# The compressed attention branch of a head as one 128-column step, key selection of the forgetting branch on 128 rows, and four seams in another order

**Trace summary.** How to read it: one execution, slowest core, us unless ns; L and a number is a source line. 1 busy time by engine, 2 the same in 40 slices (tenths; PEclk the granted TensorE clock), 3 DMA queues, 4 the chain that set the end, 5 groups by cost and what they waited for, 6 DMA issues and landing times.

```text
span 2275.2 us, 32804 instructions
## 1 busy us (share of the span) xinstructions
PE 2194.7 (96%) x12843; PEld 1904.2 (84%) x12843; DVE 868.7 (38%) x1296; ACT 751.3 (33%) x1147; POOL 933.0 (41%) x707
## 2 busy tenths in 40 slices
PE   6999999999999999999999999999988899999998
PEld 5888888778788778887887999999988798989887
DVE  3222200676555432223016422222229655565402
ACT  4333312425666533334124422212110333333213
POOL 3444444435321243544444344444434324454442
PEclk9999999999999999999999999999999999999999
DMA  4232222521000122222222222222210012222321
GB/s 157 80 105 92 92 92 92 156 78 56 20 1 2 55 85 92 92 92 92 96 94 85 77 92 89 79 92 92 92 56 1 20 38 78 89 93 92 103 100 57
DMA packets 150639, 178.98 MB, mean 79 GB/s; under 512 B 6950, under 2 KB 140431, under 8 KB 150559
## 3 DMA queue, kind: packets, MB, share of 16 engines
q1 hardware_dynamic: 150395, 177.83, 24.0%
q10 hardware_dynamic: 163, 0.04, 0.0%
HBM read 175.76 MB, written 2.10 MB: 78 GB/s over the span
## 4 chain that ended last, share of the span: by engine, by line
PE 62%; issue 22%; POOL 11%; DVE 3%; SPq 1%; ACT 0%; DMA 0%; POOLq 0%; DVEq 0%; ACTq 0%
PE ps L1677 40%; POOL wlo L623 11%; PE ps L1817 11%; PE ps L2175 3%; PE ps L2198 2%; PE ps L2081 2%; PE ps L2051 1%; PE ps L2067 1%; PE ps L1925 1%; DVE tmp L1115 1%; DVE Ad L1563 0%; PE ps L2077 0%; PE ps L2049 0%; PE ps L2132 0%; DVE Tod L1589 0%
## 5 line engine op out<-in xcount | busy, mean ns | idle before, releaser
L623 POOL TENSOR_TENSOR wlo<-raw,whi 128x512 fp32r<-128x512 f32 x638 | 839.5, 1348 | 1133.9 <-ACT whi L710 1133.8
L1677 PE MATMUL ps<-xh,whi 128*128 128x512 f32 (+2 forms) x2432 | 702.4, 335 | 14.1 <-POOL wlo L623 8.7
L1677 PE MATMUL ps<-xh,wlo 128*128 128x512 f32 (+2 forms) x2432 | 700.0, 334 | 0.0
L1677 PE MATMUL ps<-xl,whi 128*128 128x512 f32 (+2 forms) x2432 | 697.2, 333 | 0.0
L710 ACT ACTIVATE whi<-raw 128x2048 fp32r<-128x2048 f32 x160 | 305.1, 1907 | 780.1 <-PE ps L1677 470.1
L1677 PEld LDWEIGHTS ps<-xh,whi 128*128 128x128 f32 x2432 | 415.0, 189 | 66.5 <-POOL wlo L623 10.2
L1677 PEld LDWEIGHTS ps<-xh,wlo 128*128 128x128 f32 x2432 | 413.5, 189 | 46.9 <-issue 1.9
L1677 PEld LDWEIGHTS ps<-xl,whi 128*128 128x128 f32 x2432 | 413.5, 189 | 45.5
L1817 PE MATMUL ps<-act_h,wlo 128*128 (+1 forms) x528 | 208.6, 395 | 0.0
L1817 PE MATMUL ps<-act_l,whi 128*128 (+1 forms) x528 | 208.6, 395 | 0.0
L1817 PE MATMUL ps<-act_h,whi 128*128 (+1 forms) x528 | 208.6, 395 | 0.0
(11 more groups left out here) (307 smaller groups left out, 2536.1 us busy)
## 6 DMA issues: line engine op xcount, KB each, us to landing
raw<-in_w_in SPq DMA_DIRECT2D x47, 1024.0 KB, 5.1
raw<-in_ffn_wg SPq DMA_DIRECT2D x22, 1024.0 KB, 5.3
raw<-in_ffn_wu SPq DMA_DIRECT2D x22, 1024.0 KB, 5.3
raw<-in_ffn_wd SPq DMA_DIRECT2D x22, 1024.0 KB, 4.9
raw<-in_w_up SPq DMA_DIRECT2D x22, 1024.0 KB, 5.1
raw<-in_w_down SPq DMA_DIRECT2D x11, 1024.0 KB, 4.9
raw<-in_w_out SPq DMA_DIRECT2D x8, 1024.0 KB, 5.0
raw<-in_ple_w_gate SPq DMA_DIRECT2D x4, 1024.0 KB, 4.9
```

The lines of the kernel that those rows point to most:

```text
L623: last = nc.gpsimd.tensor_tensor(wlo[:, slot, d], raw[:, slot, d], whi[:, slot, d].bitcast(F32), ALU.subtract)
L1677: last = mm(ps[:, j * banks + b, 0:n], w[:, k, e * P:(e + 1) * P], x[:, k, c0:c0 + n], start=(k == 0 and q == 0), stop=(k == KD - 1 and q ...
```

**Old kernel.**

- time, median of 3 (lowest to highest): 2279.58 us (2279.15 to 2282.99)
- the profiled execution: time, span: 2277.0 us, 2275.2 us
- TensorE matmul busy, whole span: 2194.7 us (96%)
- VectorE, ScalarE, GpSimd busy: 868.7, 751.3, 933.0 us
- attention loop, 576 to 748 us (172 us): TensorE, weight load, VectorE, ScalarE busy: 165.68, 141.68, 97.75, 115.49 us
- 25 to 40 us: TensorE busy, granted clock: 11.47 of 15 us, 0.83
- 40 to 60 us: TensorE busy, granted clock: 16.21 of 20 us, 0.87
- 569 to 576 us (into the loop): TensorE busy, granted clock: 4.50 of 7 us, 1.00
- 576 to 598 us: TensorE busy, granted clock: 20.58 of 22 us, 0.92
- 748 to 756 us (out of the loop): TensorE busy, granted clock: 3.59 of 8 us, 0.95
- 756 to 775 us: TensorE busy, granted clock: 18.23 of 19 us, 0.84

**Reference program.**

```python
s_c = einsum('bkgqd,bknd->bkgqn', qq, k_cmp) * scale     # 31 compressed keys
p_c = masked_softmax(s_c, m_c) * m_c
o_c = einsum('bkgqn,bknd->bkgqd', p_c, v_cmp)
...                                                       # o_s, o_w: the same with the keys themselves, causal
return gg[..., 0:1] * o_c + gg[..., 1:2] * o_s + gg[..., 2:3] * o_w
# forgetting branch: softmax(q k^T * scale + c_q - c_k, causal) v, with c = cumsum(log sigmoid)
h = h + concat([rmsnorm(o_a), rmsnorm(o_b)]) @ w_out
```

**Patch.** The four compressed steps of a head become one, ahead of its other twelve: the scores of the four query blocks lie beside each other in 128 columns, VectorE takes four maxima and adds them, ScalarE takes one exponential without a sum, VectorE sums, one transpose turns all 128 columns, and one product with block-diagonal values (128 rows, 4 x 64 columns) gives the four outputs, which VectorE weights in one operation. So 128 steps become 104. The two operands of the gate term grow from 40 to 128 rows, with zeros in the new ones. The four seams: the rounding of the second weight unit stands between the roundings of the input on ScalarE; the first FFN's loop stands ahead of the lower bounds on VectorE and ScalarE; the exponential's table is loaded and the gate operands are staged ahead of the attention loop; at the loop's end, half of the last head's squares move into the loop and the root's table is loaded ahead of the rest.

```diff
-FOX = 3
-STEPS = [(n, i, b) for n in range(NH) for i in range(TT) for b in (0, 1, 2, FOX)]
+CMP, FOX = 2, 3
+BRANCHES = (0, 1, FOX)
+STEPS = [step for n in range(NH) for step in [(n, 0, CMP)] + [(n, i, b) for i in range(TT) for b in BRANCHES]]
+PER_HEAD = 1 + len(BRANCHES) * TT
...
-    return s % 12
+    n, i, b = STEPS[s]
+    return len(BRANCHES) * i + BRANCHES.index(b)
...
-        vcmp = at("vcmp", [32, NKV, HD], R2 + 42752)
+        vcmp = at("vcmp", [P, NKV, TT, HD], AR + U_KS * S * 4)
+        cstat = sb("cstat", [P, 4, 2 * TT])
...
-        negsel = at("negsel", [FL0 + NH, 4, P], AR + U_VW * S * 4, F32R)
-        csplit = at("csplit", [FL0 + NH, S], AR + U_VS * S * 4, F32R)
+        negsel = at("negsel", [P, 4, P], AR + U_VW * S * 4, F32R)
+        csplit = at("csplit", [P, S], AR + U_VS * S * 4, F32R)
...
-            hi_one(1)
+                if n == 4:
+                    hi_one(1)
...
+            act.wait_ge(setup, 7)
+            ffn_up(0, W_UP1, ahead=1)
             act.wait_ge(lb_step, 2)
             nc.scalar.activation(lbt[:, 0:2, :], lbt[:, 0:2, :], ACT.Exp).then_inc(lb_exp, 1)
-
-            act.wait_ge(setup, 7)
-            ffn_up(0, W_UP1, ahead=1)
             ffn_down(W_DN1, 3)
...
+            act.wait_ge(vcmp_zero, 1)
+            for i in range(TT):
+                r = slice(32 * i, 32 * i + 32)
+                nc.scalar.activation(vcmp[r, :, i, :], ps[r, SMALL_BANK, HID0 + 64:HID0 + 192].rearrange("p (g d) -> p g d", g=NKV),
+                                     ACT.Copy).then_inc(vcmp_ready, 1)
+            nc.scalar.activation(warm[:, 0:1], epsc[:], ACT.Exp).then_inc(warmed, 1)
...
+            LAST_AT = [SQ0 + TT, SQ0 + TT + 2]
+
+            def last_square(n):
+                head_square(n, NH - 1, NH, SQ_HEADS + 1 + (n // 2 + 1) * len(BRANCHES))
...
+                        if STEPS[s - 3][2] == CMP:
+                            act.wait_ge(csum_done, STEPS[s - 3][0] + 1)
+                    if b == CMP:
+                        nc.scalar.activation(prob[:, s % 3, 0:P], prob[:, s % 3, 0:P], ACT.Exp).then_inc(exp_done, 1)
+                    else:
+                        nc.scalar.activation(prob[:, s % 3, 0:w], ps[:, s % 3, 0:w], ACT.Exp, bias=stat[:, 0, slot(s):slot(s) + 1],
+                                             accum_out=stat[:, 1, slot(s):slot(s) + 1]).then_inc(exp_done, 1)
...
-                if s - SQ0 in range(2 * TT):
-                    head_square(s - SQ0, 0, NH - 1, SQ_HEADS)
+                if s - SQ0 in range(TT):
+                    for half in range(2):
+                        head_square(2 * (s - SQ0) + half, 0, NH - 1, SQ_HEADS)
+                if s in LAST_AT:
+                    for half in range(2):
+                        last_square(2 * LAST_AT.index(s) + half)
...
-                    if b == 2:
-                        nc.scalar.activation(probT[0:32, q % 3, 0, :], ps[0:32, 3 + q % 3, 0:P], ACT.Copy).then_inc(ptev_done, 1)
-                    else:
-                        nc.scalar.activation(probT[:, q % 3, 0:i + 1, :],
-                                             ps[:, 3 + q % 3, 0:(i + 1) * P].rearrange("p (k q) -> p k q", k=i + 1),
-                                             ACT.Copy).then_inc(ptev_done, 1)
-
-            for n in range(2 * TT):
-                head_square(n, NH - 1, NH, 4 * TT * (NH - 1) + (n // 2 + 1) * 4)
+                    nc.scalar.activation(probT[:, q % 3, 0:i + 1, :],
+                                         ps[:, 3 + q % 3, 0:(i + 1) * P].rearrange("p (k q) -> p k q", k=i + 1),
+                                         ACT.Copy).then_inc(ptev_done, 1)
...
+            nc.scalar.activation(warm[:, 1:2], epsc[:], ACT.Sqrt).then_inc(warmed, 1)
+            for n in range(2 * TT - 4, 2 * TT):
+                last_square(n)
...
             keep_spread(0, True)
+            ffn_up(0, W_UP1)
             dve.wait_ge(cols_ready, 3)
...
-            ffn_up(0, W_UP1)
             ffn_down(W_DN1, 0.5, lambda n: rest_of(1, n, xh, xl, "mix_norm", M))
...
+            dve.wait_ge(vtr, 2)
+            nc.vector.tensor_scalar(negsel[:].rearrange("p n q -> p (n q)"), rbs[:, M:T], 0.0, None, ALU.mult).then_inc(fl_v, 1)
+            dve.wait_ge(k_lo, 8)
+            nc.vector.memset(vcmp[:], 0.0).then_inc(vcmp_zero, 1)
+            dve.wait_ge(fl_v, 8)
+            for n in range(4):
+                stage_fox_c(n)
...
+            def weigh(st, c0, c1, g0, gates):
+
+                nc.vector.reciprocal(st[:, 2, c0:c1], st[:, 1, c0:c1]).then_inc(o_step, 1)
+                dve.wait_ge(o_step, o_n[0] + 1)
+                nc.vector.tensor_tensor(st[:, 3, g0:g0 + gates.shape[-1]], st[:, 2, g0:g0 + gates.shape[-1]], gates, ALU.mult).then_inc(o_step, 1)
+                o_n[0] += 2
+                dve.wait_ge(o_step, o_n[0])
...
+                    if b == CMP:
+                        blocks = lambda x: x.rearrange("p (i k) -> p i k", i=TT)
+                        cmax = cstat[:, 0, TT * (n % 2):TT * (n % 2 + 1)]
+                        nc.vector.tensor_reduce(cmax, blocks(ps[:, s % 3, 0:P]), AX_X, ALU.max, negate=True).then_inc(cmax_done, 1)
+                        dve.wait_ge(cmax_done, n + 1)
+                        if s >= 3:
+                            dve.wait_ge(trans_done, s - 2)
+                        nc.vector.tensor_tensor(blocks(prob[:, s % 3, 0:P]), blocks(ps[:, s % 3, 0:P]),
+                                                cmax.unsqueeze(2).to_broadcast([P, TT, 32]), ALU.add).then_inc(nmax_done, 1)
+                    else:
+                        nc.vector.tensor_reduce(stat[:, 0, slot(s):slot(s) + 1], ps[:, s % 3, 0:w], AX_X, ALU.max,
+                                                negate=True).then_inc(nmax_done, 1)
...
+                if 2 <= s < NS + 2 and STEPS[s - 2][2] == CMP:
+                    n = STEPS[s - 2][0]
+                    dve.wait_ge(exp_done, s - 1)
+                    nc.vector.tensor_reduce(cstat[:, 1, TT * (n % 2):TT * (n % 2 + 1)], blocks(prob[:, (s - 2) % 3, 0:P]), AX_X,
+                                            ALU.add).then_inc(csum_done, 1)
                 if s >= LAG_O:
                     q = s - LAG_O
                     n, i, b = STEPS[q]
+                    if b == CMP:
+                        c = TT * (n % 2)
+                        dve.wait_ge(csum_done, n + 1)
+                        weigh(cstat, c, c + TT, c, gsig[:, :, 3 * n + GATE_OF[0]])
+                        dve.wait_ge(pv_done, q + 1)
+                        nc.vector.tensor_tensor(otok[:, :, HD * n:HD * (n + 1)], ps[:, 6 + q % 2, 0:TT * HD].rearrange("p (i d) -> p i d", i=TT),
+                                                cstat[:, 3, c:c + TT].unsqueeze(2).to_broadcast([P, TT, HD]), ALU.mult).then_inc(o_done, 1)
+                        continue
...
+                    c0 = HID0 + 64 + 64 * g
+                    for i in range(TT):
+                        for kt in range(2):
+                            last = mm(ps[32 * i:32 * i + 32, SMALL_BANK, c0:c0 + 64], hid[:, 1, kt, g, :], w2[:, 1, kt, :],
+                                      start=(kt == 0), stop=(kt == 1))
...
+                    if b == CMP:
+                        mm(out_, ident_b[:], cmpneg[:].rearrange("p i k -> p (i k)"), start=True, stop=False, skip_group_check=True)
+                        for t in range(TT):
+                            for x in range(2):
+                                last = mm(out_[:, 32 * t:32 * t + 32], q_[:, e, t * P:(t + 1) * P], kch[:, x, 32 * it:32 * it + 32],
+                                          start=False, stop=(x == 1), skip_group_check=True)
                     else:
                         mm(ps[:, s % 3, w - P:w], ident_b[:], causal[:], start=True, stop=False, skip_group_check=True)
                         keys = [kfox[:, e, x, 0:w] if b == FOX else ksel[:, it, b, x, 0:w] for x in range(2)]
-                    if b == FOX:
-                        mm(out_, negsel[:, n % 4, :], csplit[:, 0:w], start=False, stop=False, skip_group_check=True)
-                    for x in range(2):
-                        last = mm(out_, q_[:, e, i * P:(i + 1) * P], keys[x], start=False, stop=(x == 1), skip_group_check=True)
+                        if b == FOX:
+                            mm(out_, negsel[:, n % 4, :], csplit[:, 0:w], start=False, stop=False, skip_group_check=True)
+                        for x in range(2):
+                            last = mm(out_, q_[:, e, i * P:(i + 1) * P], keys[x], start=False, stop=(x == 1), skip_group_check=True)
...
-                    if b == 2:
-                        last = mm(o[:, 0:HD], probT[0:32, q % 3, 0, :], vcmp[:, n // 4, :], start=True, stop=True)
+                    if b == CMP:
+                        if n == 0:
+                            pe.wait_ge(vcmp_ready, TT)
+                        last = mm(ps[:, 6 + q % 2, 0:TT * HD], probT[:, q % 3, 0, :], vcmp[:, n // 4].rearrange("p i d -> p (i d)"),
```

(65 more changed lines are left out.)

**Forecast.** The prediction took TensorE to bound the kernel in the attention loop, busy 165.68 of 172 us. It summed 19 us (loop), 10 (seams) and 2 (clock) to 31 us, so 2248 us, within 2236 to 2260.

**Effect.** About level: a run takes 0.42% less time than it did.

| | before | after |
|---|---|---|
| median (lowest to highest of 6 runs each) | 2279.24 us (2277.36 to 2282.99) | 2269.19 us (2268.38 to 2270.64) |
| ratio, 95% interval | | 0.9958 (0.9946 to 0.9969) |
| profiled execution: time, span | 2277.0, 2275.2 us | 2269.16, 2267.3 us |
| attention stretch, from the first score product to the first transposed output | 571.90 to 756.77: 184.87 us | 567.30 to 753.74: 186.44 us |
| from there to the end | 1518.43 us | 1513.56 us |

The kernel is 0.42% faster, about a third of the 31 us that were forecast. The two lowest rows of the table say where to look: the profiled execution gained 4.6 us ahead of the loop (571.90 to 567.30) and 4.9 us behind it, and the attention loop, which was to give most, grew by 1.6 us.

What follows compares the result with a forecast made beforehand.

Steps and rivals of the forecast that it cites:

- the loop's gain: Attention loop: loads, idle time, masks, transposes and gate-term waits go, some 21 us, less 2 for VectorE's longer chain: 19 us.
- a longer chain on VectorE: Compressed step in the attention loop: two passes more and a wider weighting cost 2 us, mostly under other heads' work.
- shorter stretches at the low clock: Behind the gaps: shorter gaps should shorten the stretches at a granted clock of 0.83 to 0.92, about 2 us.
- The weight loads of the compressed products: Attention loop: 9.1 us of products and 7.1 us of idle time become about 4 us of loads; 12 us go.
- Masks and 32-column transposes: Compressed branch in the attention loop: three quarters of them go, about 5 us.
- The idle time behind the product of the gate term: Scores behind the 40-row gate product wait 5.1 us; with 128 rows 4 to 5 us of it goes.
- The seams: First FFN: waits of 2.6 and 3.8 us end; loop's head: about 2.3 us; loop's end: about 1.7; together 10 us.
- The strongest way to the other side: Loop: bare compressed chain 16 us, 96 other steps' waits 24 us; 40 lost against 31 gained, 2289 us; slower: chance 0.02.

**Why the prediction was wrong: the loop's gain was there, and a collision of VectorE with GpSimd took it back.**

The change was forecast to take 31 us, to 2248 us within 2236 to 2260; it took 10 us, from 2279.24 to 2269.19 us (ratio 0.9958, 0.9946 to 0.9969).

**Main cause.** At the switch from one head to the next, VectorE casts the keys and scales the gate operands of a later head and multiplies reciprocal row sums by gates (its gate product), while GpSimd subtracts low parts. In the changed kernel these fall on each other: two casts take 1.76 us instead of 0.88, the gate operands 1.27 instead of 0.28, a gate product of two columns 1.16 instead of 0.16. TensorE waits for VectorE's outputs six times, 14.9 us in all (4.0 us before), and after such a wait it ran 5.4 us at a granted clock of 0.50. With all work kept and only ScalarE's rounding of the next queries moved behind the head's last step, so that GpSimd starts when VectorE's staging is done, the kernel took 2247.03 us (0.9865, 0.984 to 0.9889); with GpSimd's subtractions cut from 512 to 8 columns and nothing else touched, 2245.23 us. The same cut in the kernel before gave 2277.97 us against 2279.43 (0.999, 0.9977 to 1.0003). The collision cost 22 to 24 us.

The Trainium skill states this as a rule: in "SBUF — State Buffer", section "Who interferes with whom", VectorE and GpSimd share a pair of ports as an exclusive lock: it is held for a whole instruction where VectorE's copies, casts and scalar operations run in a two-port mode, and a two-tensor operation of VectorE with both inputs in SBUF contends with a GpSimd instruction that reads SBUF. By that rule a longer or later GpSimd operation costs nothing until such an operation meets it, and VectorE's reductions are spared. The traces agree: the casts, the gate operands and the gate product were held back; in the kernel before, a row maximum from PSUM took its 0.69 us at 615.50 us under GpSimd's subtraction of 615.10 to 616.37, and with the rounding moved a sum read from SBUF took its 0.28 us at 609.33 us under a GpSimd pair that began at 609.11, while the gate product behind it was held to 0.67 us.

**The step that failed.** The prediction took back 2 us for a longer chain on VectorE "which mostly lies under other heads' work", and so took VectorE's and GpSimd's work at a head switch for free, as VectorE was busy for 97.75 us of 172. In its place the runs showed a cost of 22 to 24 us, and not from the longer chain. It asked how long VectorE's operations are, not which operations of another engine they would meet once 24 short steps were gone. The warning stood in the kernel before: its gate product of three columns took 0.81 us at a head switch, under a GpSimd operation, and 0.16 us one block of queries later, with GpSimd idle.

**The clock, forecast to rise, fell.** About 2 us were to come from shorter stretches at the low clock. At the first FFN's seam that held (20 to 75 us: 0.91 before, 0.97 after, though a wait that moved to 60.5 us left 0.70 from 60.4 to 66 us), but in the loop (580 to 700 us) it sank from 1.00 to 0.87. The attention stretch with GpSimd's short subtractions is 186.44 - 159.61 = 26.8 us shorter; 14.9 - 0.4 = 14.5 us of it are the waits, and the remaining 12.3 us fit the lower clock behind them: the mean granted clock of the stretch was 0.90 over 186.44 us with the collision and 0.96 over 159.61 us without, by estimate 18.6 and 6.4 us of clock lost.

**The loop's gain, forecast as 19 us on balance, was of the right kind and somewhat larger where the collision was taken away.** The weight loads of the compressed products with the idle time ahead of them went from 9.4 + 7.2 to 2.6 + 0.0 us (12 forecast; 14.0 measured). The forecast allowed these products twice the columns; they have four times as many, 256 instead of 64, and yet a load took 208 ns instead of 183. Masks and 32-column transposes went from 3.2 + 3.1 to 0.8 and, for eight more transposes of 128 columns at 149 ns, 1.2 us by estimate: 4.3 us for the 5 forecast. The idle time behind the product of the gate term, a matmul, went from 5.1 to 0.3 us, as forecast for operands of 128 rows. The Trainium skill has in "TensorEngine Tiling (Array Packing)", section "Key Properties", that a change of tiling mode drains TensorE. The trace had idle time at operands of 32 and 40 rows between operands of 128 and has it no longer; that it was such a drain fits, and was not tested by itself. With the rounding moved and so nearly free of the collision, the attention stretch took 161.36 us against 184.87 before, 23.5 us less, of which 1.4 us are the wait at the loop's end and 0.5 us that at its head.

**The seams were over-priced.** They alone gave 2272.25 us, 7.2 us below before (0.9969, 0.9955 to 0.9983), against 10 and a share of the clock forecast. In the first FFN the 3.8 us wait for VectorE went, and the 2.6 us wait for GpSimd's low part went at 33.9 us and came back with the same 2.6 us at 60.5 us, for the fourth weight unit instead of the second. At the loop's head 2.8 us of waiting became 2.3 us, not 0.5: with the table loaded early, the wait is put down to "issue" and ends at 572.4 us, just behind GpSimd's low part of the first forgetting keys (572.2 us), which the next scores need. At the loop's end 5.1 became 3.7 us, a gain 0.3 us smaller than forecast.

**The strongest way to the other side** had the compressed step's own chain lie bare, 2 us a head, and each other step wait 0.25 us more. Neither happened: with GpSimd's work shortened the same chain ran, and of the waits for VectorE in the loop 1.3 us were left. The new waits for VectorE sit at six head switches, not in every step. One small new wait did come with the fewer steps: ten times, 3.8 us in all, TensorE waits for ScalarE's copy of a transposed block (0.3 us before), with the collision and without.

**What to carry to other kernels.**

A change that takes out short steps moves the work of every engine against every other: list the VectorE operations that work on SBUF alone around the place, and the GpSimd operations, by start and end, and ask which will meet after the shift. An operation that is far longer at one point of a loop than at the others, with the same shape, and ends together with one of the other engine, is a sign of it. Before judging a change by its total, take the same two program points in both traces: here they showed in one subtraction that the loop had gained nothing, and moving one rounding by a step was worth 22 us, more than the change.

**What the runs showed of the hardware that was not expected.**

- A gate product of 128x2 elements, 0.16 us alone, took 1.16 us beside a GpSimd subtraction of about 1.3 us, and a scaling of 40x128 elements took 1.27 us instead of 0.28.
- Behind each of four waits of 2.8 to 3.1 us, 24 us apart, the granted clock was 0.50 for about 5.5 us, and waits of 1.5 and 1.7 us were followed by shorter stretches at it (0.67 over 5.1 us, 0.73 over 5.7 us). So six waits of 14.9 us in all cost some 27 us of the attention stretch.
- After the same wait of 3.7 us at the loop's end, the rest of the kernel took 1513.56 us in the changed kernel (mean granted clock 0.99), 1518.47 us with GpSimd's subtractions shortened (0.98) and 1509.83 us with the rounding moved (0.99), with the same work in it. What decides between them stays open.
